# Loading the first-half slab of an expert's gate and up weights from ACT's queue in a two-block transformer kernel

## The chip, the cores and the metric

The kernel runs on one core of one Trainium2 chip. The metric is the device time of one execution in microseconds. For the kernel before, three runs are shown: 1812.5, 1813.31 and 1813.45 us, with a median of 1813.31 us.

## What is computed

The reference is two transformer blocks on 256 tokens of width 1024, in float32. The first block mixes two attentions and then has a mixture of experts: a router picks 4 of 32 experts for each token, and each expert is a clamped SwiGLU with a gate-and-up matrix of 1024 x 2048 and a down matrix of 1024 x 1024. The second block has a feed-forward layer, a hybrid of a Fourier branch and a differential attention, and another feed-forward layer. Only the experts matter here:

```python
def clamped_swiglu(hdn):
    x_glu = jnp.minimum(hdn[..., :D_EXPERT], SWIGLU_LIMIT)
    x_lin = jnp.clip(hdn[..., D_EXPERT:], -SWIGLU_LIMIT, SWIGLU_LIMIT)
    return x_glu * jax.nn.sigmoid(SWIGLU_ALPHA * x_glu) * (x_lin + 1)
...
    def expert_block(args):
        xb, e = args
        hdn = xb @ w_gate_up[e] + b_gate_up[e]
        return clamped_swiglu(hdn) @ w_down[e] + b_down[e]
```

The results of a token's four experts are added with the router's softmax weights.

## The kernel before

The kernel is written engine by engine, with semaphores between them. All large weights pass through one buffer, `ring`, of four slots of 4 MB (`SLOTS`, `SLAB`). What is loaded at once is a slab of 4 MB. An expert needs three: the first half of the rows of gate and up, the second half, and the down matrix. Below, F8, S8 and D8 are the first-half, second-half and down slabs of expert 8 (experts count from 0). Slab number m = 3e + 0, 1 or 2 goes into slot (MOE0 + m) % 4, so a slab takes the slot of the slab four before it: S(e+1) takes the slot of F(e), D(e+1) that of S(e), and F(e+2) that of D(e).

SP issues all these loads from one queue, in the order in which TensorE will use them. Before each it waits until TensorE has finished with the slab whose slot it takes (`expert_mm`, three semaphores for the three kinds of slab; `done(e)` is the count at which all row chunks of expert e are through). The loop over most of the experts is this (L532 is its last line):

```python
            with sp.Fori(0, NE // 4 - 1) as i:
                for j in range(12):
                    sp.wait_ge(expert_mm[j % 3], i * (4 * INL) + done(j // 3))
                    g = MOE0 + SLOTS + j
                    m = SLOTS + j
                    e = i * 4 + m // 3
                    sp.dma_start(expert_slab(g), expert_source(m, e)).then_inc(slot_full[g % SLOTS], 16)
```

TensorE works on experts in order, on the tokens of an expert in chunks of 32 rows (`CH`), one to three of them inline (`chunks`). For expert e it waits for F(e), adds the biases (L1154) and multiplies by the first half (`first_half`, L1159), waits for S(e) and multiplies by the second half (L1159 again), turns the gate selections (L1183), gathers the rows of the next expert (L1145), adds up the results of the expert before (`combine`, L1215), waits for D(e) and multiplies by the down matrix (`down`, L1205). VectorE and ScalarE apply the SwiGLU between S(e) and D(e). ScalarE (ACT) does three things for an expert, in this order: the sigmoid (`gate`), the copies of the turned selections (`selections`), and the copies of the down products from PSUM (`result`). All of its operations go through one helper, L659. ACT issues DMAs only at the kernel's start.

The loops of TensorE, VectorE and ScalarE are unrolled 16 experts deep and run twice (`PE_TURN`, `DVE_TURN`, `ACT_TURN`). After the experts come two feed-forward layers and a mixer; their slabs are issued by SP (L502), and they use the same slots.

Of the kernel before, what the change touches and what calls it, by code (L numbers as in the profile page):

```python
# [27 lines left out]
P = 128  # L28
# [3 lines left out]
KT = D // P  # L32
# [7 lines left out]
INL = 3  # L40
# [8 lines left out]
SLOTS = 4  # L49
SLAB = KT * D  # L50
PE_TURN, DVE_TURN, ACT_TURN = 16, 16, 16
# [33 lines left out]
def two_blocks(nc, a, const1, const2, out):  # L85
    with ExitStack() as ctx:
# [13 lines left out]
        def sem(name):  # L100
            if name not in sems:
                sems[name] = ctx.enter_context(nc.semaphore(name))
            return sems[name]
# [133 lines left out]
        ADA, WIN, WOUT, MOE0 = [0, 1, 5, 6, 7, 8], [2, 3, 4], 9, 10  # L237
# [22 lines left out]
        def slab_view(g):  # L260
            s = slot_of[g]
            return ring[:, s * SLAB:(s + 1) * SLAB].rearrange("p (k n) -> p k n", k=KT)
# [10 lines left out]
        for base, n in ((FF1, "ffn1"), (FF2, "ffn2")):  # L273
            for j in range(3):
                w = min(D, DFF - j * D)
# [111 lines left out]
        expert_mm = [sem("first_half_mm"), sem("gate_up_mm"), sem("expert_down_mm")]  # L387
        slot_full = [sem(f"slot{s}_full") for s in range(SLOTS)]
# [3 lines left out]
        def done(e, c=INL - 1):  # L392

            return INL * e + c + 2

        def before(e):
            return INL * e + 1

        def spare(e, c):

            return INL * (NE + 1) + 2 + (NCH - INL) * e + c - INL
# [17 lines left out]
        def chunks(eng, count, e, body, counted):  # L419


            body(done(e, 0), 0)

            def level(c):
                if c == INL:
                    return
                with eng.If(count > CH * c):
                    body(done(e, c), c)
                    level(c + 1)
                with eng.Else():  # L430
                    for s in counted:
                        eng.wait_ge(s, done(e, c - 1))
                        eng.sem_inc(s, INL - c)  # L433
            level(1)

        def load_count(eng, e):

            return eng.value_load(CNT[0:1, bass.ds(e + 1, 1)], min_val=0, max_val=T)

        def crowded(eng):  # L440

            eng.wait_ge(sem("routed"), 1)
            return eng.If(eng.value_load(CNT[0:1, NE + 2:NE + 3], min_val=0, max_val=T) > CH * INL)
# [22 lines left out]
        def gate_up_view(g):  # L466

            s = slot_of[g]
            return ring[:, s * SLAB:(s + 1) * SLAB].rearrange("p (k u n) -> p k u n", k=KT // 2, u=2)
# [3 lines left out]

        @block.sync
        def _(sp):
            def expert_source(m, e):
                if m % 3 == 2:
                    return a["w_down"][0, bass.ds(e, 1)].rearrange("o (p k) n -> p (o k) n", p=P)
                w = a["w_gate_up"][0, bass.ds(e, 1)].rearrange("o (p k) n -> p (o k) n", p=P)
                return w[:, (m % 3) * KT // 2:(m % 3 + 1) * KT // 2, :]  # L480

            def expert_slab(g):
                if (g - MOE0) % 3 == 2:
                    return slab_view(g)
                return gate_up_view(g).rearrange("p k u n -> p k (u n)")

            def load(g):
                prev = slab_before[g]
                if g == MOE0 + 1:
                    sp.wait_ge(sem("piece_mm"), wo1_done)  # L490
                elif g == WOUT2:
                    sp.wait_ge(sem("piece_mm"), down_done[0])
                elif prev is not None:
                    if MOE0 <= prev < FF1:
                        m = prev - MOE0
                        sp.wait_ge(expert_mm[m % 3], done(m // 3))
                    else:
                        sp.wait_ge(*release[prev])
                m = g - MOE0
                src = expert_source(m, m // 3) if MOE0 <= g < FF1 else sources[g]  # L500
                dst = expert_slab(g) if MOE0 <= g < FF1 else slab_view(g)[:, 0:src.shape[1], 0:src.shape[2]]
                sp.dma_start(dst, src).then_inc(slot_full[slot_of[g]], 16)  # L502

            def small(dst, src, s):
                sp.dma_start(dst, src).then_inc(sem(s), 16)

            with nc.allow_non_contiguous_dma(reason="a few small vectors"):
                for g in ADA[0:1]:
                    load(g)
                small(X, a["x"][0].rearrange("(t p) d -> p t d", p=P), "x_in")  # L510
                for g in (*range(1, WOUT + 1), MOE0 + 2):
                    load(g)

                sp.wait_ge(*release[WOUT])
                small(WR, a["w_router"][0].rearrange("(k p) n -> p k n", p=P), "router_in")
                small(BRR, bass.AP(tensor=a["b_router"].tensor, offset=a["b_router"].offset, ap=[[0, P], [1, NE]]), "router_in")
                for t in range(QUARTERS):
                    small(BDN[CH * t:CH * (t + 1)], a["b_down"][0], "bdn_in")
                for t in range(QUARTERS):
                    small(BGU_RAW[CH * t:CH * (t + 1)].rearrange("p (u n) -> p u n", u=2),  # L520
                          a["b_gate_up"][0].rearrange("e (u n) -> e u n", u=2)[:, :, t * QC:(t + 1) * QC], "bgu_in")
                for g in (MOE0, MOE0 + 1):
                    load(g)
            load(WOUT + SLOTS)

            with sp.Fori(0, NE // 4 - 1) as i:
                for j in range(12):
                    sp.wait_ge(expert_mm[j % 3], i * (4 * INL) + done(j // 3))
                    g = MOE0 + SLOTS + j
                    m = SLOTS + j  # L530
                    e = i * 4 + m // 3
                    sp.dma_start(expert_slab(g), expert_source(m, e)).then_inc(slot_full[g % SLOTS], 16)  # L532
            for g in stream[stream.index(MOE0 + 3 * NE - 8):]:
                if g == FF1:
                    with crowded(sp):
                        for s in expert_mm:
                            sp.wait_ge(s, done(NE - 1))
                        with sp.Fori(0, NE) as e:
                            sp.wait_ge(sem("combined"), spare(e, INL) - 1)
                            for j in range(3):  # L540
                                sp.dma_start(expert_slab(MOE0 + 12 + j), expert_source(j, e)).then_inc(sem("spare_in"), 16)
                        sp.wait_ge(sem("combined"), spare(NE - 1, NCH - 1))
                if g == WOUT2:

                    sp.wait_ge(sem("piece_mm"), down_done[0])
                    sp.dma_start(CS, const2[:, 0:4 * T].rearrange("p (t n) -> p t n", t=TT)).then_inc(sem("four_in"), 16)
                    sp.dma_start(CC, const2[:, 4 * T:5 * T].rearrange("p (a b) -> p a b", a=2)).then_inc(sem("four_in"), 16)
                    for j, n in enumerate(("lambda_q1_2", "lambda_k1_2", "lambda_q2_2", "lambda_k2_2")):
                        sp.dma_start(LAMR[:, j, :], a[n]).then_inc(sem("lam_in"), 16)
                load(g)  # L550
            for tt in range(TT):
                sp.wait_ge(sem("result_ready"), tt + 1)
                sp.dma_start(out[0, tt * P:(tt + 1) * P, :], XN[:, tt, :]).then_inc(sem("stored"), 16)
            sp.wait_ge(sem("stored"), 16 * TT)
# [89 lines left out]
        def _(act):  # L644
# [13 lines left out]
            def f(out_, in_, func=ACT.Copy, **kw):  # L658
                return nc.scalar.activation(out_, in_, func, **kw)  # L659
# [177 lines left out]
            def result(n, c):  # L837
                act.wait_ge(sem("expert_down_mm"), n)
                f(YS[c % INL], PS[:, DOWN_BANK[c % INL], :]).then_inc(sem("y_A"), 1)

            with act.Fori(0, NE // ACT_TURN) as i:
                for q in range(ACT_TURN):
                    e = i * ACT_TURN + q
                    n = load_count(act, e)
                    chunks(act, n, e, gate, [sem("sig")])
                    chunks(act, n, e, selections(q % 2), [sem("sgt_sb")])
                    chunks(act, n, e, result, [sem("y_A")])
            with crowded(act):
                to_spare(act, ("sig", "sgt_sb", "y_A"))
                with act.Fori(0, NE) as e:  # L850
                    for c in range(INL, NCH):
                        gate(spare(e, c), c)
                        selections(0)(spare(e, c), c)
                        result(spare(e, c), c)
                act.wait_ge(sem("combined"), spare(NE - 1, NCH - 1))
# [982 lines left out]
```

## Time and profile before

| what | value |
|---|---|
| median of three runs | 1813.31 us |
| the profiled execution's own time | 1814.41 us |
| its span in the trace | 1812.6 us |
| TensorE busy | 1523.2 us (84% of the span) |
| VectorE busy | 698.8 us (39%) |
| ScalarE busy | 420.9 us (23%) |
| bytes moved by DMA | 549.51 MB |
| share of SP's queue in the time of the 16 DMA engines | 72.2% |

The span is the stretch from the first to the last recorded instruction, and the execution's own time lies 1.8 us above it. The busy shares are means over stages that differ much: in some the weights come no faster than the DMA engines bring them, in others TensorE has more work than the loads last. The page's second part cuts the span into 40 slices of 45.3 us each, and shows for each the busy share of every engine in tenths, TensorE's granted clock, and what the DMA engines moved.

### The profile page before, as it was taken

How to read it: one execution, taken by the hardware profiler on the slowest of the kernel's cores; microseconds unless marked ns; L12 is line 12 of the kernel's file. 1: busy time of each engine (PE TensorE's matmuls, PEld its weight loads, DVE VectorE, ACT ScalarE, POOL GpSimd, SP SyncE). 2: the span in 40 equal slices, each digit the busy share in tenths (PEclk: the TensorE clock that was granted, in tenths of full speed). 3: DMA queues.
4: the chain of work that ended last, by engine and by line, in shares of the span. 5: the costliest groups of instructions: out<-in, count | busy, mean ns of one | idle time of the engine just before them, and what ended most of it. 6: DMA issues, size and time to landing. Idle time of an engine off the chain costs nothing. (4 is left out here: it accounts for less than half of the span.)

```text
span 1812.6 us, 27873 instructions
## 1 busy us (share of the span) xinstructions
PE 1523.2 (84%) x10983; PEld 918.3 (51%) x10984; DVE 698.8 (39%) x1312; ACT 420.9 (23%) x754; POOL 76.9 (4%) x86
## 2 busy tenths in 40 slices
PE   3999768887789899678978566559999899989998
PEld 2976532222123233222322111129998768879996
DVE  2536433323132422223233131335554545455554
ACT  2424311000000000000000000025444435254443
POOL 1009300000000000000000000000000000000000
PEclk9999779999899999789999888879999899999999
DMA  9755179999999998999999999982464721144460
GB/s 371 291 221 221 27 313 402 428 427 430 426 430 426 428 392 341 418 429 429 412 430 427 431 426 429 432 331 108 156 248 163 293 93 47 48 197 186 152 239 28
DMA packets 53874, 549.51 MB, mean 303 GB/s; under 512 B 4417, under 2 KB 5194, under 8 KB 41386
## 3 DMA queue, kind: packets, MB, share of 16 engines
q1 hardware_dynamic: 51240, 542.66, 72.2%
q0 software_dynamic: 1744, 3.53, 0.6%
q8 instruction: 147, 2.41, 0.5%
q10 hardware_dynamic: 690, 0.48, 0.1%
q14 instruction: 53, 0.43, 0.1%
HBM read 545.59 MB, written 1.07 MB: 302 GB/s over the span
## 5 line engine op out<-in xcount | busy, mean ns | idle before, releaser
L1159 PE MATMUL PS<-ring,HT 128*32 128x512 f32 x3008 | 371.6, 640 | 43.9 <-DMA ring<-in_w_gate_up 36.9
L1394 DVE TENSOR_TENSOR weights_low<-ring,weights_high 128x1024 fp32r<-128x1024 f32 x204 | 250.8, 1235 | 197.6 <-ACT weights_high L659 197.5
L920 PE MATMUL PS<-ht_high,weights_high 128*128 128x256 f32 x1024 | 294.6, 288 | 8.6 <-DVE weights_low L1394 5.3
L921 PE MATMUL PS<-ht_low,weights_high 128*128 128x256 f32 x1024 | 293.6, 287 | 0.0
L922 PE MATMUL PS<-ht_high,weights_low 128*128 128x256 f32 x1024 | 293.3, 286 | 0.0
L1159 PEld LDWEIGHTS PS<-ring,HT 128*32 128x32 f32 x3008 | 98.3, 117 | 294.2 <-issue 244.5
L659 ACT ACTIVATE weights_high<-ring 128x1024 fp32r<-128x1024 f32 x204 | 213.4, 1053 | 109.3 <-PE PS L922 105.4
L1674 DVE TENSOR_SCALAR arena<-PS 128x256 f32<-128x256 f32 x47 | 19.9, 424 | 553.8 <-PE PS L1159 553.8
L659 ACT ACTIVATE arena<-PS 128x256 f32<-128x256 f32 (+3 forms) x201 | 87.4, 439 | 516.4 <-PE PS L1205 346.5
L920 PEld LDWEIGHTS PS<-ht_high,weights_high 128*128 128x128 f32 x1024 | 200.6, 196 | 10.6 <-issue 10.5
L921 PEld LDWEIGHTS PS<-ht_low,weights_high 128*128 128x128 f32 x1024 | 200.6, 196 | 0.1
L922 PEld LDWEIGHTS PS<-ht_high,weights_low 128*128 128x128 f32 x1024 | 200.5, 196 | 0.0
L1205 PE MATMUL PS<-ring,arena 128*32 128x512 f32 x1504 | 170.0, 599 | 12.6 <-PEq L433 11.4
L659 ACT ACTIVATE arena<-arena 128x256 f32<-128x256 f32 (+3 forms) x53 | 21.2, 400 | 483.5 <-DVE arena L1674 480.3
L1205 PEld LDWEIGHTS PS<-ring,arena 128*32 128x32 f32 x1504 | 54.9, 111 | 127.3 <-issue 123.0
L1215 PE MATMUL PS<-arena 64*128 64x512 f32 x384 | 105.1, 676 | 15.1 <-PEq L433 12.4
L1154 PE MATMUL PS<-bgu_high,expert_rows 128*128 128x512 f32 x47 | 26.1, 556 | 80.5 <-DMA ring<-in_w_gate_up 52.3
L1382 DVE SCALAR_TENSOR_TENSOR arena<-arena,vals 128x512 f32<-128x512 f32 x128 | 87.7, 748 | 4.4
L1215 PEld LDWEIGHTS PS<-arena 64*128 64x128 f32 x384 | 43.0, 211 | 65.3 <-issue 65.2
L1145 PE MATMUL PS<-XN,arena 128*32 128x256 f32 x768 | 55.3, 420 | 19.0 <-ACTq L433 15.8
L1154 PEld LDWEIGHTS PS<-bgu_high,expert_rows 128*128 128x128 f32 x47 | 9.7, 206 | 121.4 <-issue 121.4
L920 PE MATMUL PS<-weights_high,hidden_high 128*128 128x512 f32 x176 | 68.6, 390 | 0.0
(251 smaller groups left out, 1446.3 us busy)
## 6 DMA issues: line engine op xcount, KB each, us to landing
ring<-in_w_gate_up SPq DMA_DIRECT2D x64, 4096.0 KB, 26.2
ring<-in_w_down SPq DMA_DIRECT2D x32, 4096.0 KB, 30.0
ring<-in_w_in SPq DMA_DIRECT2D x7, 4096.0 KB, 13.7
ring<-in_w_ada SPq DMA_DIRECT2D x6, 4096.0 KB, 14.5
ring<-in_ffn_wg SPq DMA_DIRECT2D x4, 4096.0 KB, 14.2
ring<-in_ffn_wu SPq DMA_DIRECT2D x4, 4096.0 KB, 19.2
ring<-in_ffn_wd SPq DMA_DIRECT2D x4, 4096.0 KB, 14.1
ring<-in_w_out SPq DMA_DIRECT2D x2, 4096.0 KB, 13.9
```

The lines of the kernel that those rows point to most:

```text
L659: return nc.scalar.activation(out_, in_, func, **kw)
L920: mm(out_, lhs[0], rhs[0], start=first, stop=False, **kw)
L921: mm(out_, lhs[0], rhs[1], start=False, stop=False, **kw)
L922: return mm(out_, lhs[1], rhs[0], start=False, stop=last, **kw)
L1145: ins = mm(PS[CH * t:CH * (t + 1), ROW_BANK[c % INL], 0:QC], SEL[:, tt, o:o + CH], XN[:, tt, t * QC:(t + 1) * QC], start=tt == 0, stop=tt ...
L1154: mm(PS[:, c % INL, :], esel.rearrange("p t i -> p (t i)"), rows_, start=n == 0, stop=False, skip_group_check=True)
L1159: ins = mm(PS[CH * t:CH * (t + 1), c % INL, :].rearrange("p (u n) -> p u n", u=2), XTE[b][c % INL][:, KT // 2 * half + k, :], w[:, k, :, q ...
L1205: ins = mm(PS[CH * g:CH * (g + 1), DOWN_BANK[c % INL], :], HID[c % INL][:, k + j, :], slab_view(slab)[:, k + j, h * HALF:(h + 1) * HALF], ...
L1215: ins = mm(total(tt, h), SGT[b][c % INL][r, tt * P:(tt + 1) * P], YS[c % INL][r, :], start=False, stop=False, skip_group_check=True)
L1382: return v.scalar_tensor_tensor(out=out_, in0=in0, scalar=scalar, in1=in1, op0=op0, op1=op1)
L1394: v.tensor_tensor(low, w, high, ALU.subtract).then_inc(sem("split_low"), 1)
L1674: v.tensor_scalar(GC, PS[:, c % INL, 0:QC], 7.0, None, ALU.min).then_inc(sem("gate_min"), 1)
```

## The change

ACT's program gets a new helper, `next_first_half`, called after `result` of each expert. It waits until the down products of expert e are done, and issues the load of F(e+2), which takes D(e)'s slot. SP's loop leaves out every slab with m % 3 == 0. ACT issues F2 to F29, 28 slabs; SP keeps F0, F1, F30 and F31, and all second-half and down slabs. In the second pass of ACT's loop the last four experts issue nothing (`act.If(i < 1)`). Sources, destinations, sizes and semaphores of the loads are the same as before.

```diff
@@ -396,6 +396,17 @@
+        def expert_source(m, e):
+            if m % 3 == 2:
+                return a["w_down"][0, bass.ds(e, 1)].rearrange("o (p k) n -> p (o k) n", p=P)
+            w = a["w_gate_up"][0, bass.ds(e, 1)].rearrange("o (p k) n -> p (o k) n", p=P)
+            return w[:, (m % 3) * KT // 2:(m % 3 + 1) * KT // 2, :]
+
+        def expert_slab(g):
+            if (g - MOE0) % 3 == 2:
+                return slab_view(g)
+            return gate_up_view(g).rearrange("p k u n -> p k (u n)")
...
@@ -525,9 +525,11 @@
             with sp.Fori(0, NE // 4 - 1) as i:
                 for j in range(12):
-                    sp.wait_ge(expert_mm[j % 3], i * (4 * INL) + done(j // 3))
                     g = MOE0 + SLOTS + j
                     m = SLOTS + j
+                    if m % 3 == 0:
+                        continue
+                    sp.wait_ge(expert_mm[j % 3], i * (4 * INL) + done(j // 3))
                     e = i * 4 + m // 3
                     sp.dma_start(expert_slab(g), expert_source(m, e)).then_inc(slot_full[g % SLOTS], 16)
@@ -838,6 +840,11 @@
+            def next_first_half(q, e):
+                g = MOE0 + 3 * (q + 2)
+                act.wait_ge(sem("expert_down_mm"), done(e))
+                act.dma_start(expert_slab(g), expert_source(3 * (q + 2), e + 2)).then_inc(slot_full[g % SLOTS], 16)
+
             with act.Fori(0, NE // ACT_TURN) as i:
                 for q in range(ACT_TURN):
                     e = i * ACT_TURN + q
@@ -845,6 +852,11 @@
                     chunks(act, n, e, gate, [sem("sig")])
                     chunks(act, n, e, selections(q % 2), [sem("sgt_sb")])
                     chunks(act, n, e, result, [sem("y_A")])
+                    if q < ACT_TURN - 4:
+                        next_first_half(q, e)
+                    else:
+                        with act.If(i < 1):
+                            next_first_half(q, q)
```

The two functions at the top are moved out of SP's program unchanged.

## Rows read from the trace of the kernel before

**Rows 1.** The page's second part: TensorE, its clock and the DMAs in 40 slices.
```profile
PE   3999768887789899678978566559999899989998
...
PEclk9999779999899999789999888879999899999999
DMA  9755179999999998999999999982464721144460
GB/s 371 291 221 221 27 313 402 428 427 430 426 430 426 428 392 341 418 429 429 412 430 427 431 426 429 432 331 108 156 248 163 293 93 47 48 197 186 152 239 28
```

**Rows 2.** Windows: engines in seven stretches of the expert stage and one behind it.
```profile
core 0: us, PE busy (x) PEld busy (x) DVE busy (x) ACT busy (x) POOL busy (x), PEclk, DMA share, GB/s
...
420.00:513.00 93.00, 67.08 (x522) 20.88 (x512) 25.37 (x59) 6.17 (x13) 0.00 (x0) 0.92 1.00 428
513.00:640.00 127.00, 115.70 (x984) 38.50 (x984) 41.26 (x96) 10.20 (x23) 0.00 (x0) 0.98 1.00 428
640.00:720.00 80.00, 73.94 (x614) 24.59 (x610) 22.04 (x50) 7.22 (x16) 0.00 (x0) 0.98 0.87 357
720.00:880.00 160.00, 128.15 (x967) 42.13 (x960) 45.63 (x105) 10.47 (x21) 0.00 (x0) 0.88 1.00 426
880.00:900.00 20.00, 18.83 (x160) 7.17 (x161) 6.80 (x16) 3.03 (x7) 0.00 (x0) 1.00 0.92 385
900.00:940.00 40.00, 31.27 (x258) 10.56 (x250) 15.31 (x35) 2.79 (x6) 0.00 (x0) 1.00 1.01 428
940.00:1200.00 260.00, 171.34 (x1192) 51.31 (x1192) 62.72 (x141) 13.35 (x29) 0.00 (x0) 0.86 1.00 428
1230.00:1812.00 582.00, 559.76 (x3692) 510.54 (x3690) 291.87 (x394) 250.87 (x393) 0.53 (x1) 0.98 0.40 152
```

**Rows 3.** Waits of TensorE from 420 to 514 us: total, times, longest.
```profile
PE PS L1159 <- DMA ring<-in_w_gate_up: 9.4, 3, 3.7
PE PS L1154 <- DMA ring<-in_w_gate_up: 9.2, 3, 4.0
```

**Rows 4.** Waits of TensorE from 514 to 940 us, the longest two.
```profile
PE PS L1154 <- issue: 10.3, 1, 10.3
PE PS L1183 <- issue: 7.9, 6, 1.4
```

**Rows 5.** Waits of TensorE from 940 to 1200 us, the longest two.
```profile
PE PS L1154 <- DMA ring<-in_w_gate_up: 43.1, 8, 6.6
PE PS L1159 <- DMA ring<-in_w_gate_up: 27.5, 8, 6.7
```

**Rows 6.** DMA queues from 13 to 15 us: packets, MB, share of 16 engines.
```profile
DMA packets 286, 0.80 MB, mean 399 GB/s; under 512 B 23, under 2 KB 38, under 8 KB 286
...
q1 hardware_dynamic: 146, 0.57, 71.6%
q10 hardware_dynamic: 140, 0.23, 31.4%
```

**Rows 7.** Timeline of SP's queue: the issues of D8, F9, F10, D18, F19 and F22.
```profile
468.53 0.33 SPq L532 DMA_DIRECT2D ring<-in_w_down  x1
479.71 9.69 SPq L532 DMA_DIRECT2D ring<-in_w_gate_up  x2
...
509.50 0.33 SPq L532 DMA_DIRECT2D ring<-in_w_gate_up  x1
...
786.28 0.33 SPq L532 DMA_DIRECT2D ring<-in_w_down  x1
799.32 5.28 SPq L532 DMA_DIRECT2D ring<-in_w_gate_up  x2
...
897.20 0.33 SPq L532 DMA_DIRECT2D ring<-in_w_gate_up  x1
```

**Rows 8.** DMA issues from 467 to 481 and 785 to 800 us: KB, us to landing.
```profile
ring<-in_w_down SPq DMA_DIRECT2D x1, 4096.0 KB, 33.2
ring<-in_w_gate_up SPq DMA_DIRECT2D x1, 4096.0 KB, 33.1
...
ring<-in_w_down SPq DMA_DIRECT2D x1, 4096.0 KB, 24.5
ring<-in_w_gate_up SPq DMA_DIRECT2D x1, 4096.0 KB, 22.2
```

**Rows 9.** Timeline of TensorE: down products of expert 8, first-half products of expert 9.
```profile
505.58 3.64 PE L1205 MATMUL PS<-ring,arena 128*32 128x512 f32 x32 [0.31 <-PEq L433]
513.22 0.79 PE L1154 MATMUL PS<-bgu_high,expert_rows 128*128 128x512 f32 x1 [4.00 <-DMA ring<-in_w_gate_up]
...
514.37 5.54 PE L1159 MATMUL PS<-ring,HT 128*32 128x512 f32 x32
```

**Rows 10.** Timeline of TensorE: down products of expert 18, first-half products of expert 19.
```profile
818.81 3.64 PE L1205 MATMUL PS<-ring,arena 128*32 128x512 f32 x32 [0.31 <-PEq L433]
823.15 0.49 PE L1154 MATMUL PS<-bgu_high,expert_rows 128*128 128x512 f32 x1 [0.70 <-PEq L433]
```

**Rows 11.** Timeline of ACT: the copy of expert 8's down products.
```profile
509.27 0.60 ACT L659 ACTIVATE arena<-PS 128x512 f32<-128x512 f32 x1 [8.78 <-PE PS L1205]
```

**Rows 12.** Timeline of TensorE: the down products of the last expert.
```profile
1200.36 3.64 PE L1205 MATMUL PS<-ring,arena 128*32 128x512 f32 x32 [0.40 <-PEq L433]
```

More of the change, by code:

```diff
@@ L475, in _ @@
         def _(sp):
[L476 to L485, printed above, removed]
             def load(g):
```

## The prediction

> **What bounds the kernel now.** I read the page's slices first. From the sixth slice to the twenty-sixth the DMA engines are busy nine tenths or more of nearly every slice and move about 428 GB/s; these are the 32 experts. In most slices after them TensorE is nine tenths busy and the DMAs far from it [rows 1, 2]. The change touches only the expert stage, so the question is what sets the end of that stage, at 1204.0 us, when the last down products are through [rows 12]; the 600 us after it follow unchanged.
>
> The windows and TensorE's waits divide the stage. Up to 513 us TensorE waits for slabs: from 420 us on, 9.2 us at the biases (the first-half slab isn't there) and 9.4 us at the products (mostly the second-half slab) [rows 3]. DMA share is 1.00 [rows 2]: the DMAs are the bound. From 514 to 940 us no wait for a slab is among the longest; the largest is 10.3 us with "issue" beside it, one stop at the wrap of the loop of 16 experts, and the next total is 7.9 us in six pieces [rows 4]. In that stretch TensorE's own chain is the bound, and the DMAs show it: their share falls to 0.87 between 640 and 720 us and to 0.92 between 880 and 900 us, where they have no free slot [rows 2]. At 897.2 us, when the down products of expert 20 end, SP issues F22 [rows 7], and from then on the DMAs never rest: 1.01 and 1.00 at 428 GB/s, with TensorE waiting 43.1 us for first halves and 27.5 us at the products [rows 2, 5]. The end of the stage is therefore "TensorE's chain up to 897.2 us, then so many bytes at 428 GB/s". A microsecond lost in the chain between 513 and 897 us, or a microsecond of DMA rest after 897 us, is a microsecond of the whole. A wait moved about inside the last stretch costs nothing.
>
> **The order before.** With one queue, slabs land in the order of use, 4.19 MB / 428 GB/s = 9.8 us apart. D8 is issued at 468.53 and lands 33.2 us later, at 501.7; F9 is issued at 479.71 and lands 33.1 us later, at 512.8 [rows 7, 8]. TensorE wants D8 at 505.58, so D8 has 3.9 us of room, and starts F9 at 513.22, at once when it lands [rows 9].
>
> **The change, part by part.**
>
> *SP's loop* loses 28 waits and 28 issues of 0.33 us each [rows 7]. SP has nothing else to do, and the slabs before and after are released in the same order by the same engine, so SP wasn't holding a later load back. Worth nothing.
>
> *ACT's program* gains a wait, the arithmetic for the address and an issue for each of 28 experts. The wait is for down products that `result` has just waited for and copied, so it is met. What is queued behind it is the sigmoid of the next expert, which comes much later: ACT idled 8.78 us before this copy, and is busy 13.35 us of the last 260 [rows 11, 2]. The issue of 0.33 us (SP's row) is hidden there. But F slabs are issued later than now. SP issues F10 at 509.50; ACT's copy of the same expert's products runs from 509.27 to 509.87 [rows 7, 11], and its issue can come only after it: 0.4 us at least, and about 0.6 us with the address. It costs something only where the DMAs have run dry or TensorE's chain hangs on the slab. I count two such places, F22 and one in the poorly fed stretch of 640 to 720 us: 1.2 us, bounds 0.4 (F22 alone, without the address) and 2.4 (four places).
>
> *The order of the transfers* is the large part. F(e+1) is now in a queue of its own, and D(e) no longer goes before it. Does a second queue get served beside a full first one? Early in the kernel ACT's small loads run beside SP's 4 MB slabs: from 13 to 15 us, SP's queue (q1) moves 146 packets and ACT's (q10) moves 140, one for one, and the total holds at 399 GB/s [rows 6]. The expert slabs have equal sizes in both queues, so I take equal shares. Then F9, issued near 480.3 us with F8's rest, S8 and D8 before it, takes half of the bandwidth until it is complete, about 20 us later. It is complete near 500 us, when TensorE can't use it yet. The four slabs F8, S8, D8 and F9 together are through when they were before, at 512.8, but the last of them is now D8. D8 is wanted at 505.58.
>
> Step A, into the chain. D8's products start at 512.8 in place of 505.6. They take 3.64 us, or up to 5.54 us, which is what 32 such products took just after a wait for a slab (the first of expert 9), against 3.64 us otherwise [rows 9]; I take 5.54, because the wait is as long. They end at 518.4; 0.7 us later (the gap in rows 10) the biases of expert 9 start at 519.1, about 1 us for both, and its first 32 products, now at full speed, end at about 519.1 + 0.9 + 3.6 = 523.6. Before, they ended at 514.37 + 5.54 = 519.9. The chain is 3.7 us late. Bounds: nothing, if D8 still lands by 505.6; 5.9 us (519.1 less 513.22), if the faster first products aren't had.
>
> Step B, later in the same chain. D18 is issued at 786.28 and lands 24.5 us later, at 810.8; F19 is issued at 799.32 and lands 22.2 us later, at 821.5 [rows 7, 8]. D18 is wanted at 818.81 [rows 10], 8.0 us of room. Swapped, D18 lands when F19 did, 821.5, and since these slabs are issued when TensorE frees their slots, all of it 3.7 us late: 825.2. It is wanted at 818.8 + 3.7 = 822.5. It waits 2.7 us, and its products then take 3.64 to 5.54 us; I take the middle, +1.0. The chain is 3.7 us later again: 7.4 us in all. Bounds 0 and 5 for this step. I take nothing for the other experts of the stretch; the bound for them is one more step of this size, 3.7 us.
>
> After F22 the tail stays bound by bytes. TensorE will wait for down slabs where it waited for first halves, but the queue never empties, as two SP slabs are under way whenever ACT's slab has landed. Zero, with an upper bound of 3 us for rests of the DMAs where a slot is freed late.
>
> The rate itself: what two queues of such packets carry together, no row shows. The nearest is the 399 GB/s of rows 6, with far smaller packets, against 428 GB/s. If mixed stretches lost all of that difference, 7%, the loss would count in the tail, where eight F slabs (F22 to F29) are mixed for about 8 x 19.6 = 157 us: 11 us. I take nothing, because the small packets explain the lower figure, and keep 11 us as a bound.
>
> **Sum.** 3.7 + 3.7 + 1.2 = 8.6 us. On the profiled execution's own time this is 1814.4 + 8.6 = 1823.0 us; the median of the runs is 1.1 us lower, so I predict 1822 us, +0.5%. Within 0.2%, 3.6 us, I call it the same, about what a measurement of this kernel can tell.
>
> **Rivals.**
>
> *Nothing moves (same).* DMAs are the bound, the bytes are the same, and a queue is only a name. Against it: the chain between 513 and 897 us is not bound by bytes and can be made late. It needs D8 late by less than 3.9 us and D18 by less than 8.0 us, or both steps at half their price. Time: 1813.3 us plus the 0.4 to 1.2 us of ACT's later issues, 1814 us. The Trainium skill ("DMA: Bandwidth & Descriptors", section "Issuing engines are not separate DMA queues") says that DMAs issued by different engines run on the same 16 DMA engines and interleave, and that a second issuing engine saves only issue time. By its last part the time would stay at about 1813 us; by its first part, interleaving, the order of landing changes, and that is my forecast. Rows 6 agree with the interleaving.
>
> *The early first half helps (faster).* If D8 still lands by 505.6, F9 is there when D8's products end at 509.2. The 4.00 us wait before expert 9 [rows 9] shrinks to 0.7, and the first 32 products take 3.64 us in place of 5.54: 3.3 + 1.9 = 5.2 us earlier into the chain, 1808 us. It decides at 3.9 us of lateness of D8. This needs an arbitration that lets D8 through first and F9 before its turn, and rows 6 speak against it; but in DMA-bound stretches the 43.1 us of waits for first halves [rows 5] show how large a thing it would be if the DMAs had anything to give.
>
> *The mixed streams are slower (much slower).* The 7% of rows 6 applies to large packets too: +11 us in the tail, and D slabs land later still, so that steps A and B grow by a few us. Time: 1822 + 11 + 4 = 1837 us. For it: 399 GB/s. Against it: the packets there are small, 0.57 MB in 146 and 0.23 MB in 140, so 4 KB and less.
>
> **Chances.** My forecast (+4 to +16 us) 0.60; nothing moves 0.15; faster 0.10; much slower 0.15. So faster 0.10, same 0.15, slower 0.75. The likeliest case's own range is 1817 to 1829 us. The range of 8 in 10 takes in "same" and "much slower": 1811 to 1839 us.
>
> **What the profile after would show.** ACT's queue (q10) carries 28 x 4.19 = 117 MB more, and SP's as much less. ACT's slabs land some 20 us after issue, and SP's down slabs later than before, 35 to 40 us. TensorE's waits for w_gate_up at L1154 nearly vanish, and waits for w_down appear at L1205, most of them in the last stretch. Expert 9's first-half products start near 519 us with no wait right before them. The DMA share between 640 and 720 us stays near 0.87, F22 is issued near 905 us instead of 897.2, and the last down products end near 1212 us. The prediction is wrong if D8's products start by 506 us (then the queues don't share as rows 6 say), or if the GB/s of the last stretch isn't 428.

## The result, and the profile after

The changed kernel takes 1823.51 us (median of 4 runs, 1823.0 to 1823.63) against 1812.9 us of the kernel before on the same chip (1812.15 to 1813.45): a ratio of 1.0058, 95% interval 1.0041 to 1.0076. The change makes the kernel slower by 10.6 us. The profiled execution takes 1823.63 us with a span of 1821.8 us, 9.2 us more than the profiled one of before in both.

The page's DMA part and the issues show that the change does what it says. 28 slabs have moved to ACT's queue (q10):

```profile
q1 hardware_dynamic: 47208, 425.22, 56.6%
q10 hardware_dynamic: 4722, 117.92, 15.3%
...
ring<-in_w_gate_up SPq DMA_DIRECT2D x36, 4096.0 KB, 24.1
ring<-in_w_down SPq DMA_DIRECT2D x32, 4096.0 KB, 34.0
ring<-in_w_gate_up ACTq DMA_DIRECT2D x28, 4096.0 KB, 24.3
```

TensorE's waits for slabs, over the whole expert stage (228 to 1230 us), have moved from the first halves to the down slabs. Before, the waits for `in_w_down` were 1.2 us in the whole stage, and those for `in_w_gate_up` 52.3 us at the biases and 36.9 us at the products. Now they are the largest group (L1217 is the line of the down products in this kernel, L1166 the biases, L1171 the first-half and second-half products):

```profile
PE PS L1217 <- DMA ring<-in_w_down: 54.7, 10, 10.0
...
PE PS L1166 <- DMA ring<-in_w_gate_up: 17.9, 6, 6.6
PE PS L1171 <- DMA ring<-in_w_gate_up: 13.3, 5, 4.0
```

The issues of D8 (SP) and F9 (ACT), of D18 and F19, and of F22 (the last row), with the time to landing of the first four. These answer to [rows 7, 8]:

```profile
469.54 0.33 SPq L534 DMA_DIRECT2D ring<-in_w_down  x1
...
787.10 0.33 SPq L534 DMA_DIRECT2D ring<-in_w_down  x1
...
485.91 0.35 ACTq L846 DMA_DIRECT2D ring<-in_w_gate_up  x1
...
801.50 0.37 ACTq L846 DMA_DIRECT2D ring<-in_w_gate_up  x1
...
906.56 0.35 ACTq L846 DMA_DIRECT2D ring<-in_w_gate_up  x1
```

```profile
ring<-in_w_down SPq DMA_DIRECT2D x1, 4096.0 KB, 42.9
ring<-in_w_gate_up ACTq DMA_DIRECT2D x1, 4096.0 KB, 24.9
...
ring<-in_w_down SPq DMA_DIRECT2D x1, 4096.0 KB, 38.4
ring<-in_w_gate_up ACTq DMA_DIRECT2D x1, 4096.0 KB, 24.8
```

D8 lands at 469.5 + 42.9 = 512.4; before it was 501.7. F9 lands at 485.9 + 24.9 = 510.8, ahead of D8, which was issued 16.4 us earlier. D18 lands at 825.5 instead of 810.8, F19 right behind it at 826.3. From 488 to 508 us, while F9 is under way beside S8 and D8, the two queues move nearly the same number of bytes (packets, MB, share of the 16 engines):

```profile
q1 hardware_dynamic: 152, 4.42, 51.6%
q10 hardware_dynamic: 131, 4.16, 48.5%
```

The same two places in TensorE's timeline, which answer to [rows 9, 10]:

```profile
512.52 5.61 PE L1217 MATMUL PS<-ring,arena 128*32 128x512 f32 x32 [5.42 <-DMA ring<-in_w_down]
518.84 0.49 PE L1166 MATMUL PS<-bgu_high,expert_rows 128*128 128x512 f32 x1 [0.71 <-PEq L444]
...
825.57 6.09 PE L1217 MATMUL PS<-ring,arena 128*32 128x512 f32 x32 [4.56 <-DMA ring<-in_w_down]
832.44 0.49 PE L1166 MATMUL PS<-bgu_high,expert_rows 128*128 128x512 f32 x1 [0.78 <-PEq L444]
```

At expert 8 TensorE waits 5.42 us for D8, and its 32 products then take 5.61 us where they took 3.64. At expert 18 it waits 4.56 us, the products take 6.09 us, and expert 19 starts 9.3 us later than before (832.44 against 823.15).

The longer products are TensorE's clock. Windows over the first 20 down products of expert 8 and over the first products of expert 9, then, of the kernel before, over its down products of expert 8 (the third column from the right is the granted clock as a share of 2.4 GHz):

```profile
512.50:516.00 3.50, 3.48 (x20) 0.86 (x24) 0.00 (x0) 0.00 (x0) 0.00 (x0) 0.50 1.04 449
519.50:523.00 3.50, 3.50 (x33) 0.93 (x32) 0.00 (x0) 0.00 (x0) 0.00 (x0) 1.00 1.04 449
...
505.60:509.00 3.40, 3.40 (x32) 1.07 (x32) 3.40 (x12) 0.00 (x0) 0.00 (x0) 1.00 1.08 458
```

After the idle time before D8 the products begin at 0.50, the lower of the two levels (1.2 GHz), and end at the upper one; over all 32 (512.5 to 518.2 us) the clock is 0.65, and 3.64 of 5.61 us is 0.65. At expert 18 it is 0.59 over the products, and 3.64 of 6.09 us is 0.60. So a wait of 5.42 us cost 7.4 us, and one of 4.56 us cost 7.0 us.

The last part of the stage. ACT issues F22 at 906.56, where SP did at 897.20 [rows 7]: 9.4 us later. The last down products start at 1208.02 (the row below), where they did at 1200.36 [rows 12]: 7.7 us later. The other 1.5 us of the 9.2 come behind the expert stage, where both kernels do the same (610.1 us from the end of these products to the end of the span, and 608.6 us before); no run tells why. From the issue of F22 to there it is 301.5 us, and was 303.2 us. The tail costs nothing, although TensorE waits for slabs all through it, the last time right here:

```profile
1208.02 3.64 PE L1217 MATMUL PS<-ring,arena 128*32 128x512 f32 x32 [2.33 <-DMA ring<-in_w_down]
```

And the rate. Two windows of 240 us in the tail, 900 to 1140 us of the kernel before and, 9 us later, 909 to 1149 us of the changed one, in which eight slabs come through the second queue. The last two columns are the DMA share and the GB/s:

```profile
900.00:1140.00 240.00, 166.31 (x1206) 51.62 (x1202) 65.40 (x146) 13.35 (x29) 0.00 (x0) 0.89 1.00 429
```

```profile
909.00:1149.00 240.00, 166.59 (x1214) 50.88 (x1210) 66.21 (x147) 13.35 (x29) 0.00 (x0) 0.87 1.00 429
```

429 GB/s in both: two queues carry what one carries.

### The profile page after: what moved, and what is told of

The parts are those of the page before. It is cut to its first block and busy times, and to the rows that moved or that the text cites. A ratio compares the mean times of both kernels' runs of the same rounds, so it can differ in the third digit from the quotient of the medians.

```text
span 1821.8 us, 27899 instructions
## 1 busy us (share of the span) xinstructions
PE 1523.8 (84%) x10983; PEld 917.3 (50%) x10984; DVE 698.8 (38%) x1312; ACT 420.9 (23%) x754; POOL 77.0 (4%) x86
## 5 line engine op out<-in xcount | busy, mean ns | idle before, releaser
L1171 PE MATMUL PS<-ring,HT 128*32 128x512 f32 x3008 | 349.3, 609 | 21.8 <-DMA ring<-in_w_gate_up 13.3
L1217 PE MATMUL PS<-ring,arena 128*32 128x512 f32 x1504 | 186.9, 648 | 63.1 <-DMA ring<-in_w_down 54.7
L1171 PEld LDWEIGHTS PS<-ring,HT 128*32 128x32 f32 x3008 | 95.1, 112 | 251.5 <-issue 230.0
L1217 PEld LDWEIGHTS PS<-ring,arena 128*32 128x32 f32 x1504 | 55.6, 118 | 195.2 <-issue 127.3
L1157 PE MATMUL PS<-XN,arena 128*32 128x256 f32 x768 | 60.7, 453 | 21.8 <-ACTq L444 14.8
L933 PE MATMUL PS<-weights_low,hidden_high 128*128 128x512 f32 x176 | 68.5, 389 | 0.0
L934 PE MATMUL PS<-weights_high,hidden_low 128*128 128x512 f32 x176 | 68.5, 389 | 0.0
```

The source lines that it names most:

```text
L933: mm(out_, lhs[0], rhs[1], start=False, stop=False, **kw)
L934: return mm(out_, lhs[1], rhs[0], start=False, stop=last, **kw)
L1157: ins = mm(PS[CH * t:CH * (t + 1), ROW_BANK[c % INL], 0:QC], SEL[:, tt, o:o + CH], XN[:, tt, t * QC:(t + 1) * QC], start=tt == 0, stop=tt ...
L1171: ins = mm(PS[CH * t:CH * (t + 1), c % INL, :].rearrange("p (u n) -> p u n", u=2), XTE[b][c % INL][:, KT // 2 * half + k, :], w[:, k, :, q ...
L1217: ins = mm(PS[CH * g:CH * (g + 1), DOWN_BANK[c % INL], :], HID[c % INL][:, k + j, :], slab_view(slab)[:, k + j, h * HALF:(h + 1) * HALF], ...
```

## The experiments

The theory is the one of the prediction, here called the order: a slab in a second queue takes half of the bandwidth while it is under way, so it lands early, and everything issued before it in SP's queue and not through lands up to one slab's time (9.7 us) later (D8's time from issue to landing grew by just that, from 33.2 to 42.9 us; D18's grew by 13.9 us). That costs where a pushed slab had less room than that, and where TensorE's chain isn't caught up afterwards. The rivals are a lower rate of mixed streams, ACT's later issue, and a cost of ACT's queue or program for each slab.

For most of the experiments the expectation gives a number from a replay, an estimate worked out with the trace of the kernel before: TensorE's stage times and its waits for other things are taken from there, every slab takes 9.7 us when a queue is alone, two queues take turns with packets of equal size, a slab is issued when its slot is freed, and ACT's 0.7 us later (the changed kernel's timeline shows 0.91 less 0.23 us, below). For the full change this gives +8 to +12 us, which was worked out with its result known; the figures for the other runs were on record before them.

**Even and odd experts.** The two halves of the change: SP keeps the first-half slabs of the odd experts in one run, of the even ones in the other.

```diff
+ON_ACT = (0, 2)          # the other run: (1, 3)
@@ SP's loop
-                    if m % 3 == 0:
+                    if m % 3 == 0 and (m // 3) % 4 in ON_ACT:
                         continue
@@ ACT's loop
+                    if (q + 2) % 4 not in ON_ACT:
+                        continue
                     if q < ACT_TURN - 4:
                         next_first_half(q, e)
```

Expected, even:

> Only the first-half slabs of even experts (F2, F4, ... F28, 14 of them) are issued by ACT, those of odd experts stay in SP's queue. Theory of the order (a slab in a queue of its own takes half of the bandwidth and pushes back the SP slabs that were queued before it; only those pushed past the moment when TensorE wants them cost): F9 and F19 are in SP's queue again, so D8 and D18 aren't pushed by them. But F10 is issued while F9, S9 and D9 are under way, and F20 while F19, S19 and D19 are. I replayed the slabs with the issue times, the landing times and TensorE's stage times of the kernel before, 9.7 us a slab and equal shares: +7 us by expert 10 and +15 us by expert 20, +16 us at the end, 1829 us. That is more than the full change costs, with half of the slabs. Rival, the rate (mixed streams carry less): half the mixed bytes, half the cost, +5 us, 1818 us. Rival, ACT's later issue: half of it, +5 us or less. By the two steps as the prediction told them, which looked at D8 and D18 alone: about 0.

Expected, odd:

> The mirror of the run before: only the first-half slabs of odd experts (F3, F5, ... F29, 14 of them) are issued by ACT, F9 and F19 among them. Theory of the order, by the same replay: +4 to +5 us into the chain at expert 9 (D8 late), nearly nothing more at expert 19 (D18 just in time), +6 us at the end, 1819 us (range 4 to 8). By the two steps of the prediction: +7 us. Rival, the rate: +5 us, the same as for the even ones. The two runs together tell them apart: the order wants the even half dearer than the odd one by 10 us, the rate wants both equal.

Measured: even 1824.84 us, a ratio of 1.0067 (1.0053 to 1.0081) to the 1813.02 us of before; odd 1817.47 us, 1.0027 (1.0017 to 1.0038). That is +11.8 and +4.5 us for the same number of bytes in ACT's queue. The rate and the cost for each slab are out as main causes, since both want the two alike (the two intervals don't overlap). The even half alone costs as much as the whole, and it leaves F9 and F19 where they were. So the prediction's two steps, which hang on F9 and F19, can't be the whole story, while the replay has the order of the two right, and the sizes within 5 us.

**The later issue alone.** The kernel before, with one more wait in SP's loop:

```diff
                     sp.wait_ge(expert_mm[j % 3], i * (4 * INL) + done(j // 3))
+                    if j % 3 == 2:
+                        sp.wait_ge(sem("y_A"), i * (4 * INL) + done(j // 3))
```

> The kernel before, all slabs in SP's queue; SP waits for the copy of expert e's down products (y_A) before it issues F(e+2), as late as ACT's program allows, without ACT issuing anything. This prices the later issue alone. Theory of the order: 0 to +1.5 us (the prediction took 1.2 us for it). Rival, the later issue is the cause: +8 to +10 us.

Measured: 1812.85 us, 1.0001 (0.9992 to 1.0011). The later issue costs nothing that can be measured. How late ACT is, the changed kernel's timeline shows: the copy of expert 8's down products starts at 518.21 and the issue of F10 at 519.12, 0.91 us behind it; SP issued it 0.23 us behind it (509.50 against 509.27 [rows 7, 11]).

```profile
518.21 0.60 ACT L661 ACTIVATE arena<-PS 128x512 f32<-128x512 f32 x1 [15.88 <-PE PS L1217]
519.12 0.35 ACTq L846 DMA_DIRECT2D ring<-in_w_gate_up  x1
```

**Another slab of each expert.** ACT issues the down slabs in one run, the second halves in another; SP keeps the rest.

```diff
-            def next_first_half(q, e):
-                g = MOE0 + 3 * (q + 2)
-                act.wait_ge(sem("expert_down_mm"), done(e))
-                act.dma_start(expert_slab(g), expert_source(3 * (q + 2), e + 2)).then_inc(slot_full[g % SLOTS], 16)
+            def next_slab(q, e):
+                m = 3 * (q + 1) + 2                          # second halves: + 1
+                g = MOE0 + m
+                act.wait_ge(sem("gate_up_mm"), done(e))      # second halves: "first_half_mm"
+                act.dma_start(expert_slab(g), expert_source(m, e + 1)).then_inc(slot_full[g % SLOTS], 16)
```

SP's loop leaves out m % 3 == 2 in the one run and m % 3 == 1 in the other. The down slabs are issued after the sigmoids of expert e, the second halves before them.

> ACT issues another slab of each expert: the down slab D(e+1), which takes S(e)'s slot, for 28 experts, after the sigmoid of expert e; all first-half and second-half slabs stay with SP. As many bytes in ACT's queue as in the full change. Theory of the order: D(e+1) now overtakes F(e+1) and S(e+1), which are wanted sooner and have less room (F9 starts as it lands). Replay: +15 to +18 us, 1829 us, with TensorE waiting for w_gate_up and hardly for w_down. Rival, the rate or ACT's queue as such: the same +10 us as the full change.

> ACT issues the second-half slab S(e+1) of 28 experts, as soon as the first-half products of expert e are done; the first-half and down slabs stay with SP. Theory of the order: S(e+1) overtakes D(e) and F(e+1), and F(e+1) has the least room of all: replay +18 to +21 us, 1832 us. Rival, any slab in a second queue costs alike: +10.6 us.

Measured: down slabs 1830.31 us, 1.01 (1.0085 to 1.0116), +17.3 us; second halves 1831.53 us, 1.0101 (1.0086 to 1.0117), +18.9 us over the 1812.65 us of their kernel before. As many bytes as in the change, and 1.6 and 1.8 times its cost. In both runs the DMAs move 428 to 429 GB/s in the tail (930 to 1170 us), so it isn't the rate. What is pushed back decides: the down slabs, which the change pushes, have the most room (3.9 us at expert 8, 8.0 at expert 18); the first halves, which these two push, had none, as expert 9 started as F9 landed. In the run with the down slabs, TensorE's largest waits in the tail (950 to 1215 us) are for first and second halves again:

```profile
PE PS L1172 <- DMA ring<-in_w_gate_up: 47.2, 8, 10.3
PE PS L1167 <- DMA ring<-in_w_gate_up: 13.1, 3, 6.2
```

**All slabs from ACT's queue.** One queue again, with the order of use:

```diff
@@ SP's program: the loop over the experts is gone
@@ ACT's loop
+                    next_slab(0, i, q, e)
                     chunks(act, n, e, gate, [sem("sig")])
+                    next_slab(1, i, q, e)
                     chunks(act, n, e, selections(q % 2), [sem("sgt_sb")])
                     chunks(act, n, e, result, [sem("y_A")])
+                    next_slab(2, i, q, e)
```

where `next_slab(k, i, q, e)` waits for `expert_mm[k]` of expert e and issues slab 3e + k + 4.

> ACT issues all 84 slabs of the loop (second half, down and next first half of every expert), in the order of use, and SP none of them. One queue again, but ACT's. Theory of the order: the order of landing is that of the kernel before, so the cost is only what ACT issues later: 0 to +2 us, 1814 us. Rival, ACT's queue or program costs for each slab: three times the full change, +32 us.

Measured: 1814.58 us, 1.0007 (0.9998 to 1.0016). 84 slabs through ACT's queue cost 1.9 us by the medians (from nothing to 2.9 us by the interval), 28 cost 10.6. They are issued at the same places of ACT's program as in the three runs with one kind of slab. It is not the queue, and not ACT's program; it is that there are two queues. The page of this run has 45.6% of the DMA engines' time in q10:

```profile
q10 hardware_dynamic: 12786, 352.80, 45.6%
...
ring<-in_w_gate_up ACTq DMA_DIRECT2D x56, 4096.0 KB, 25.8
ring<-in_w_down ACTq DMA_DIRECT2D x28, 4096.0 KB, 29.2
```

This run also shows by accident what lateness in the tail is worth. Near the end, where SP takes over with expert 29's second half, there are two queues for a moment. S29, issued by SP at 1098.37, lands at 1122.5; D28, issued by ACT at 1076.40, takes 43.7 us and lands at 1120.1; F29, issued at 1085.77, takes 53.7 us, is overtaken by S29 and lands at 1139.5. TensorE waits for D28 and then for F29:

```profile
1120.13 5.64 PE L1215 MATMUL PS<-ring,arena 128*32 128x512 f32 x32 [9.13 <-DMA ring<-in_w_down]
1139.81 0.79 PE L1164 MATMUL PS<-bgu_high,expert_rows 128*128 128x512 f32 x1 [14.04 <-DMA ring<-in_w_gate_up]
...
1202.08 3.64 PE L1215 MATMUL PS<-ring,arena 128*32 128x512 f32 x32 [0.40 <-PEq L444]
```

Expert 29 started at 1120.58 in the profile of before and starts here at 1139.81, 19 us late. Two experts on, the last down products start at 1202.08, 1.7 us later than before [rows 12]. The bytes were under way all the time, and where bytes set the time a wait is handed back.

**The ends and the middle.** ACT issues F2 to F8 and F22 to F29 in one run, F9 to F21 in the other. A general form of both loops, with the experts in a list (of the other run: 9 to 21):

```diff
+ON_ACT = [2, 3, 4, 5, 6, 7, 8, 22, 23, 24, 25, 26, 27, 28, 29]
@@ SP's loop
+                    mine = [t for t in range(NE // 4 - 1) if m % 3 or t * 4 + m // 3 not in ON_ACT]
...
@@ ACT's loop
+                    first, second = q + 2 in ON_ACT, q < ACT_TURN - 4 and q + 2 + ACT_TURN in ON_ACT
```

(`If`s on the loop's register pick the passes in which a slab is issued.)

> ACT issues only the first-half slabs of the stretches that wait for bytes: F2 to F8 and F22 to F29, 15 of 28; F9 to F21 stay with SP. Theory of the order: what is late in these stretches is caught up by the time the next chain starts, or never mattered: replay +0.7 to +1.4 us, 1814 us. Rival, the rate: 15 of 28 slabs mixed, most of them in the stretches where the bytes set the time, +6 us or more. Rival, ACT's queue or its program costs by itself for each slab: 15/28 of 10.6, +5.7 us.

> The complement: ACT issues only F9 to F21, 13 of 28; all others stay with SP. Theory of the order: nearly the whole cost, replay +7 to +10 us, 1821 us. Rivals, the rate or a cost for each slab: +5 us or less, and less than the run before.

Measured: the ends 1813.49 us, 1.0 (0.999 to 1.001) against 1813.58 us; the middle 1821.3 us, 1.0038 (1.0024 to 1.0052), +7.7 us by the medians. 15 slabs cost nothing that can be measured, and 13 cost most. That TensorE does wait for down slabs in the run with the ends, and it doesn't matter, its waits over the stage show:

```profile
PE PS L1234 <- DMA ring<-in_w_down: 38.3, 6, 10.2
```

**Two slabs.** F9 and F19 alone, and F10 and F20 alone (`ON_ACT = [9, 19]` and `[10, 20]`).

> ACT issues two slabs only, F9 and F19, the ones on which the prediction's steps A and B rest. Theory of the order: replay +4 to +8 us (A 4, B 0 to 4); the prediction's own steps say 7.4 us. A cost for each slab would be 2/28 of 10.6, 0.8 us.

> ACT issues two other slabs only, F10 and F20. They are issued while F9 (F19) itself is still under way in SP's queue, and S9 and D9 (S19 and D19) are behind it. The prediction took nothing for them. Replay: F9 is 1 us late and D9 7 us, D19 5 us more: +9 to +13 us, as much with two slabs as the full change with 28. A cost for each slab would be 0.8 us; the prediction's two steps say 0.

Measured: F9 and F19 1814.42 us, 1.0004 (0.9994 to 1.0013), at the same level as before. F10 and F20 1826.87 us, 1.0068 (1.005 to 1.0085), +13.3 us by the medians: two slabs cost at least as much as all 28 (the intervals overlap), and more than F9 to F21 together, which has them both and was measured on the same chip.

In the run with F9 and F19, step A is there in small, and the wait has another place. F9 was issued while S8 was still to come, so it is S8 that TensorE waits for (L1188 is the line of the products):

```profile
PE PS L1188 <- DMA ring<-in_w_gate_up: 12.0, 1, 12.0
...
518.23 3.64 PE L1188 MATMUL PS<-ring,HT 128*32 128x512 f32 x32
```

The first is from its waits between 500 and 530 us, the second from its timeline: the first products of expert 9 end at 521.9, 2.0 us later than before (514.37 + 5.54 = 519.9 [rows 9]). Step B is there too: TensorE waits 9.18 us for S18 and 2.96 us for D18, and expert 19 starts 5.0 us late (828.10 against 823.15). Expert 21's biases start 3.2 us late (900.15 against 896.94), and the last down products 1.3 us (1201.64 against 1200.36). So both steps happen, and the lateness is lost again: in the time of the whole nothing of it can be measured.

In the run with F10 and F20 the pushed slabs are those without room. F10 was issued at 505.78, at the end of D8's products, while F9 was still under way in SP's queue and S9 behind it (L1183 is the line of the biases):

```profile
514.34 0.79 PE L1183 MATMUL PS<-bgu_high,expert_rows 128*128 128x512 f32 x1 [9.40 <-DMA ring<-in_w_gate_up]
...
531.08 4.50 PE L1188 MATMUL PS<-ring,HT 128*32 128x512 f32 x40 [1.32 <-DMA ring<-in_w_gate_up]
...
843.80 8.92 PE L1188 MATMUL PS<-ring,HT 128*32 128x512 f32 x64 [7.77 <-DMA ring<-in_w_gate_up]
```

Expert 9 waits 9.40 us for F9 instead of 4.00, but most of that is because TensorE came to it earlier: it starts 1.1 us late (514.34 against 513.22). It waits 1.32 us more for S9, and expert 10 starts 2.9 us late (556.83 against 553.91). Expert 19 starts 1.6 us late (824.75) and waits 7.77 us for S19, where nothing of the kind was among the longest waits [rows 4]. Expert 20 starts at 868.60 instead of 856.69 and expert 21 at 908.86, both 11.9 us late. Nearly all of it comes at expert 19. In the full change this doesn't happen, because F9 and F19 are in ACT's queue themselves and are through when F10 and F20 are issued.

**The stop at the wrap.** The kernel before with `PE_TURN = 32`, and the changed kernel with the same.

```diff
-PE_TURN, DVE_TURN, ACT_TURN = 16, 16, 16
+PE_TURN, DVE_TURN, ACT_TURN = 32, 16, 16
```

> The kernel before with TensorE's loop unrolled 32 experts deep, so that it never wraps and the stop of 10.3 us before expert 16 is gone. It asks whether every microsecond of TensorE's chain between 513 and 897 us is worth a microsecond, as the prediction said. If so: -8 to -10 us, 1804 us. By the replay with equal shares the DMAs are behind by then (share 1.00 from 720 to 880 us) and TensorE would only wait for the next slabs: 0 to -2 us.

> The changed kernel with TensorE's loop unrolled 32 deep, as in the run before. It asks whether the cost of the order stays when the stop at the wrap is gone. Theory of the order: D8 and the slabs of expert 18 are late as before, +8 to +11 us over the 1806.5 us of the unrolled kernel without the change, 1816 us. If the stop at the wrap had been part of the cost of the change, it would be less than +5 us.

Measured: without the change 1806.45 us, 0.9963 (0.9949 to 0.9977), 6.2 us faster than before; with the change 1816.41 us, 1.0015 (1.0006 to 1.0024). The change costs 10.0 us by these medians, which are of two chips, and 9.3 us by the distances from the kernel before on each (6.2 us faster, 3.1 us slower), about as with the wrap. The first of the two beats both kernels. The stop of 10.3 us [rows 4] is gone there, but only 6.2 us came back, because TensorE now waits for slabs in the stretch behind it (730 to 940 us):

```profile
PE PS L1154 <- DMA ring<-in_w_gate_up: 16.2, 4, 4.9
PE PS L1159 <- DMA ring<-in_w_gate_up: 8.9, 2, 6.4
```

## Why the prediction was right, and where it was not

*Which engine bounds which stretch:* right, with one limit. The ends, where bytes set the time, cost nothing (1.0), and the middle costs 7.7 of 10.6 us. The limit is the sentence that a microsecond of TensorE's chain between 513 and 897 us is a microsecond of the whole. 10.3 us taken out of the chain gave 6.2 us, and the 3.2 us by which expert 21 was late with F9 and F19 didn't reach the end in a size that can be measured. DMA share is 1.00 from 720 to 880 us [rows 2]: there the DMAs are catching up, and a short lateness of TensorE is lost in that. The profile of before hides this at expert 19, which starts there with no wait for a slab [rows 10]. In the other runs with the old order at that place it starts within 1.8 us of the same time, but after waiting for F19: 5.37 us with SP's later issue (822.62), 4.39 us with the ends (821.36) and 6.54 us with all slabs on ACT's queue (822.48). There the bytes set the time already.

*SP's loop is worth nothing, and ACT's wait is met:* the run with SP's later issue and the one with all slabs on ACT's queue bear it out. The 1.2 us for the later issue was more than the run with SP's later issue shows (nothing, within an interval of 1.5 us below to 2.0 us above). As a duration, 0.4 to 0.6 us a slab was said, and 0.7 us is measured at F10 (0.91 less 0.23).

*Equal shares of two queues:* right. From 488 to 508 us SP's queue moved 4.42 MB and ACT's 4.16 MB. D8 landed at 512.4, and the prediction said 512.8. F9 was further off: it was to be issued near 480.3 and to be complete near 500, and was issued at 485.91, because expert 7's down products were late already, and landed 24.9 us later at 510.8. It cost nothing, as expert 9 started at 518.84.

*The rate:* right to take nothing; 429 GB/s with and without mixing. The bound of 11 us wasn't needed.

*Step A:* predicted D8's products to start at 512.8, measured 512.52; expert 9 at 519.1, measured 518.84. The first products of expert 9 start at 519.50 and end, at 3.64 us, near 523.1: 3.2 us late, where 3.7 was said. In the waits it went as told, if less far: those for first halves at the biases fell from 52.3 to 17.9 us and didn't nearly vanish.

*Step B:* mis-sized. D18 was to wait 2.7 us and to lose 1.0 us in its products. It waited 4.56 us and lost 6.09 - 3.64 = 2.5 us, and expert 19 started 9.3 us late in all, where 7.4 was said. D18's landing was right (825.5, and 825.2 was said), but not the reason. Step A's 3.7 us was to be carried in TensorE's chain up to expert 18, and it wasn't:

```profile
778.27 0.49 PE L1166 MATMUL PS<-bgu_high,expert_rows 128*128 128x512 f32 x1 [0.80 <-PEq L444]
802.17 0.49 PE L1166 MATMUL PS<-bgu_high,expert_rows 128*128 128x512 f32 x1 [1.64 <-DMA ring<-in_w_gate_up]
...
776.90 0.49 PE L1154 MATMUL PS<-bgu_high,expert_rows 128*128 128x512 f32 x1 [0.80 <-PEq L433]
799.68 0.49 PE L1154 MATMUL PS<-bgu_high,expert_rows 128*128 128x512 f32 x1 [0.65 <-PEq L433]
```

These are the starts of experts 17 and 18, after and then before: 1.4 and 2.5 us late, when it had been 4.9 us at experts 11 to 14. Such starts scatter (expert 17 starts at 772.7 to 774.9 us in the three other runs with the old order at that place), so the size is uncertain. What was behind was the bytes. The window from 513 to 821 us, of the changed kernel and of the one before (GB/s in the last column):

```profile
513.00:821.00 308.00, 260.98 (x2092) 86.23 (x2084) 90.60 (x206) 24.29 (x52) 0.00 (x0) 0.94 0.95 403
...
513.00:821.00 308.00, 263.18 (x2083) 87.60 (x2087) 92.69 (x211) 23.69 (x51) 0.00 (x0) 0.93 0.97 409
```

It is 403 GB/s against 409, and 408 to 409 in those three runs. 6 GB/s over 308 us is 1.8 MB, or 4.3 us at 428 GB/s, and D18 landed 4.0 us after F19's old time of 821.5. So D18 came as late as said, while TensorE was there at 821.0 and not at 822.5, and the wait was longer. The rest is the clock (0.59 over D18's products), for which 1.0 us was taken and 2.5 us measured.

*The sum:* 8.6 us was predicted on the profiled execution and 9.2 us measured; by the medians it is 10.6 us. The likeliest time of 1822 us was 1.5 us low. Part of this closeness is luck: the 1.2 us for the later issue isn't there, step A's lateness shrank on the way, and step B's place cost 6.8 us (9.3 less 2.5) instead of 3.7.

*What the sum hung on:* here the prediction was wrong, in a way that its number doesn't show. It gave the whole cost to two pairs, F9 before D8 and F19 before D18, and took nothing for the other 26 slabs. But those two slabs alone cost 0.8 us, the 14 even ones without them 11.8 us, and F10 and F20 alone 13.3 us. The costs don't add up slab by slab: 11.8 and 4.5 us for the halves, 10.6 for the whole; 13.3 us for F10 and F20, 7.7 us for F9 to F21. What one slab pushes back depends on which slabs are still in SP's queue, and that depends on where the slabs before it went. The two places in the profile are where the lateness of the full set comes out, and not two causes that could be undone one at a time. The replay, which carries the whole queue along, had the ranking of the runs with a moved order nearly right, missed one of them (4 to 8 us for F9 and F19, measured 0.8) and was 4 us high for the even half.

*The rule of the Trainium skill* ("DMA: Bandwidth & Descriptors", section "Issuing engines are not separate DMA queues": a second issuing engine saves issue time only) is wrong for this kernel if it is read as "no effect on the time" (+10.6 us), and right in its other half, that the DMAs interleave (51.6% and 48.5% of the engines' time from 488 to 508 us). Interleaving is the cost.

## What to carry to other kernels

With one queue the slabs here landed in the order of issue. The second queue gave this up: a slab in it took half of the bandwidth (48.5% of the engines' time from 488 to 508 us) and delayed whatever was issued before it and wasn't through. If the DMAs are full and the loads were in the order of use, that can only move a load that is wanted later ahead of one that is wanted sooner, and the price is the lateness beyond the room of the slab that is pushed, at the places where the consumer's chain, not the bytes, sets the time. Don't price such a change pair by pair; carry the whole queue along, and ask for each pushed slab how long before its use it lands.

## What the runs showed of the hardware that was not expected

- A wait for a slab is followed by slower products. The 32 down products of expert 8 took 5.61 us after a wait of 5.42 us, those of expert 18 took 6.09 us after 4.56 us, and 3.64 us without a wait. The granted clock says why: it was 0.65 and 0.59 over these products, and 1.00 over those without a wait. The two waits in the chain cost 2.0 and 2.5 us more than their own length.
- TensorE's loop of 16 experts stops for 10.3 us where it wraps (9.5 us in the changed kernel). Unrolled over all 32 experts it doesn't, and the kernel is 6.2 us faster; why the loop stops there, no run here tells.
